# Two-layer hybrid decoder trunk with routed experts: ScalarE issues the w2 transfers of the expert stage

## The diff under test

The two functions on SyncE that issue the transfers of w2 are gone, and ScalarE issues them: both halves of step c right behind silu of step c, each behind the same value of `f_lo` as before. ScalarE now also reads the item's expert number into a register. SyncE keeps w1 and w3, with their waits as they were.

```diff
-        def load2(r, expert, c, w, raw_free):
-            n = w // (2 * P)
-            sp.wait_ge(f_lo, raw_free)
-            sp.dma_start(e_w2[:, r, 0:n], moe2[:, bass.ds(expert * (NCH * FK) + c * 4 + r * n, n), :]
-                         ).then_inc(e_loaded2[r], 16)
...
                           for q in range(4):
                               load13(q, expert, 1, WIDTH[1], done + FIRST_13[q])
-                          for r in range(2):
-                              load2(r, expert, 0, WIDTH[0], done + LAST_2[r])
                           with sp.Fori(2, STEPS - 1) as c:
                               for q in range(4):
                                   load13(q, expert, c, UFF, done + c * PER_STEP + (q + 1 - PER_STEP))
-                              for r in range(2):
-                                  load2(r, expert, c - 1, UFF, done + c * PER_STEP + (r + 5 - PER_STEP))
...
                           for q in range(3):
                               load13(q, following, 0, WIDTH[0], done + c * PER_STEP + q + 1)
-                          for r in range(2):
-                              load2(r, expert, c, WIDTH[c], done + c * PER_STEP + r + 5)
                           load13(3, following, 0, WIDTH[0], done + c * PER_STEP + 4)
...
                   def e_work(i, tokens):
-                      g0 = i * STEPS
+                      g0, done = i * STEPS, i * PER_ITEM
+                      expert = act.value_load(item[0:1, 1, bass.ds(i, 1)], min_val=0, max_val=NE - 1)
+
+                      def load2(c, w):
+                          n = w // (2 * P)
+                          first_step = isinstance(c, int) and c == 0
+                          for r in range(2):
+                              act.wait_ge(f_lo, done + LAST_2[r] if first_step else done + c * PER_STEP + (5 + r))
+                              act.dma_start(e_w2[:, r, 0:n], moe2[:, bass.ds(expert * (NCH * FK) + c * 4 + r * n, n), :]
+                                            ).then_inc(e_loaded2[r], 16)
...
                           fn(e_silu[:, 0, 0:w], bank[5][:, 0:w], ACT.Silu).then_inc(silu_out[0], 1)
+                          load2(c, w)
                           hi13(1, g0 + c + 1, w_next)
```

More of the change, by code:

```diff
@@ L612, in _ @@
                               load13(q, expert, c, WIDTH[c], done + (c - 1) * PER_STEP + q + 1)
-                          for r in range(2):
-                              load2(r, expert, c - 1, UFF, done + (c - 1) * PER_STEP + r + 5)
                           following = expert_of(i + 1)
```

## The computation

```python
def swiglu(h, w1, w3, w2):
    return (jax.nn.silu(h @ w1) * (h @ w3)) @ w2

def moe_ffn(h, w_router, w1, w3, w2):      # h: 512 tokens x 1024
    logits = (xt @ w_router).astype(jnp.float32)
    top_v, top_i = lax.top_k(logits, TOP_K)            # 2 of 8
    gates = jax.nn.softmax(top_v, axis=-1)
    ...
    def expert_block(args):
        xb, e = args
        return swiglu(xb, w1[e], w3[e], w2[e])         # 1024 -> 2816 -> 1024
    ...
    out = jnp.zeros((n_tok, d), h.dtype).at[tok_sorted].add(y_rows)
```

## Baseline

| | before |
|---|---|
| median of 3 runs | 2298.19 us |
| lowest, highest | 2291.94, 2304.77 us |
| profiled execution, its own time | 2299.12 us |
| its span | 2297.5 us |
| granted TensorE clock, mean of the span | 0.944 |
| PE busy | 2089.9 us (91%) |
| PE weight load busy | 1749.7 us (76%) |
| DVE busy | 1332.7 us (58%) |
| ACT busy | 1098.5 us (48%) |
| POOL busy | 225.7 us (10%) |
| DMA | 419.51 MB, mean 183 GB/s |

### Its profile

The page is one execution under the profiler, slowest core; times in us unless marked ns, Lnnn a source line. Parts: engine busy times, 40 slices in busy tenths (PEclk is TensorE's granted clock), DMA queues, the critical chain, the costliest instruction groups (busy, mean ns, idle before and its releaser), DMA issues.

```text
span 2297.5 us, 30731 instructions
## 1 busy us (share of the span) xinstructions
PE 2089.9 (91%) x10850; PEld 1749.7 (76%) x10851; DVE 1332.7 (58%) x1461; ACT 1098.5 (48%) x1244; POOL 225.7 (10%) x214
## 2 busy tenths in 40 slices
PE   6988986999999499888959999999999999999996
PEld 5975885888888389667948878878878878788785
DVE  4545553544544353465448765698866577655654
ACT  3442423433434333534227654577755476545543
POOL 2122001000100102310131000001010010000000
PEclk9997997999999689889959999999999999999998
DMA  8120027665663550200429975599975589854852
GB/s 187 60 65 1 1 74 275 210 204 171 200 202 129 101 139 29 65 1 1 175 91 357 323 274 188 172 390 338 387 280 204 197 303 328 301 183 161 289 183 66
DMA packets 237496, 419.51 MB, mean 183 GB/s; under 512 B 30996, under 2 KB 117088, under 8 KB 237408
## 3 DMA queue, kind: packets, MB, share of 16 engines
q1 hardware_dynamic: 231264, 405.73, 52.1%
q0 software_dynamic: 6144, 12.64, 2.4%
HBM read 407.48 MB, written 16.87 MB: 185 GB/s over the span
## 4 chain that ended last, share of the span: by engine, by line
PE 77%; DVE 9%; issue 5%; DMA 4%; ACT 4%; POOL 0%; DVEq 0%; ACTq 0%; SPq 0%; POOLq 0%
PE bank L900 19%; PE bank L901 18%; PE bank L902 18%; PE bank L1319 3%; PE bank L1320 3%; DMA b_e_w<-in_moe_w_dram 3%; DVE b_e_w_lo L2348 2%; PE bank L1086 2%; PE bank L1343 2%; PE bank L1344 2%; PE bank L1077 1%; PE bank L1009 1%; PE bank L1050 1%; ACT b_e_w_hi L1729 1%; PE bank L1068 1%
## 5 line engine op out<-in xcount | busy, mean ns | idle before, releaser
L2348 DVE TENSOR_TENSOR b_e_w_lo<-b_e_w,b_e_w_hi 128x2048 fp32r<-128x2048 f32 (+1 forms) x194 | 405.8, 2109 | 81.8 <-ACT b_e_w_hi L1729 81.3
L1729 ACT ACTIVATE b_e_w_hi<-b_e_w 128x2048 fp32r<-128x2048 f32 (+1 forms) x192 | 339.1, 1770 | 113.4 <-PE bank L902 75.2
L900 PE MATMUL bank<-b_e_w_hi,b_e_xT 128*128 128x512 f32 (+1 forms) x768 | 293.8, 383 | 10.9 <-DVE b_e_part L2383 8.5
L902 PE MATMUL bank<-b_e_w_hi,b_e_xT 128*128 128x512 f32 (+1 forms) x768 | 289.4, 377 | 0.0
L901 PE MATMUL bank<-b_e_w_lo,b_e_xT 128*128 128x512 f32 (+1 forms) x768 | 289.0, 376 | 0.0
L2354 DVE TENSOR_TENSOR b_e_w_lo<-b_e_w,b_e_w_hi 128x2048 fp32r<-128x2048 f32 (+1 forms) x96 | 202.4, 2108 | 47.3 <-ACT b_e_w_hi L1735 47.2
L1735 ACT ACTIVATE b_e_w_hi<-b_e_w 128x2048 fp32r<-128x2048 f32 (+1 forms) x96 | 170.3, 1774 | 81.5 <-PE bank L902 63.5
L900 PE MATMUL bank<-b_w_hi,b_hT_hi 128*128 128x256 f32 (+2 forms) x576 | 180.8, 314 | 2.8 <-DVE b_hT_lo L1854 2.8
L901 PE MATMUL bank<-b_w_lo,b_hT_hi 128*128 128x256 f32 (+2 forms) x576 | 181.0, 314 | 0.0
L900 PEld LDWEIGHTS bank<-b_e_w_hi,b_e_xT 128*128 128x128 f32 x768 | 146.7, 191 | 44.5 <-DVE b_e_w_lo L2348 10.2
L902 PE MATMUL bank<-b_w_hi,b_hT_lo 128*128 128x256 f32 (+2 forms) x576 | 180.2, 313 | 0.0
(11 more groups left out here) (413 smaller groups left out, 4053.8 us busy)
## 6 DMA issues: line engine op xcount, KB each, us to landing
b_e_w<-in_moe_w_dram SPq DMA_DIRECT2D x244, 1024.0 KB, 7.4
b_f_w<-in_ffn_w_dram SPq DMA_DIRECT2D x92, 512.0 KB, 5.0
b_e_w<-in_moe_w_dram SPq DMA_DIRECT2D x48, 512.0 KB, 4.0
b_f_w<-in_ffn_w_dram SPq DMA_DIRECT2D x23, 1024.0 KB, 4.8
b_w_raw<-in_w_in_dram SPq DMA_DIRECT2D x6, 1552.0 KB, 6.6
b_wo_raw<-in_w_out_dram SPq DMA_DIRECT2D x8, 1024.0 KB, 7.3
b_w_raw<-in_w_in_dram SPq DMA_DIRECT2D x4, 1560.0 KB, 8.4
b_w_raw<-in_w_in_dram SPq DMA_DIRECT2D x4, 1536.0 KB, 14.1
```

Source lines behind the costliest of these rows:

```text
L900: mm(dst, ah, bh, start=start, stop=False)
L902: return mm(dst, al, bh, start=False, stop=stop)
L1729: fn(e_w13_hi[:, q, :, 0:w], e_w13[:, q, :, 0:w], ACT.Copy).then_inc(f_hi, 1)
L2348: tt(e_w13_lo[:, q, :, 0:w], e_w13[:, q, :, 0:w], e_w13_hi[:, q, :, 0:w].bitcast(F32), ALU.subtract).then_inc(f_lo, 1)
```

## Expected

The prediction took TensorE to bound the stage. ScalarE's issues mostly fit into idle time, and 12 us of waits for VectorE, about two thirds absorbed, gave 2298 + 4 = 2302 us, range 2287 to 2322.

## On the chip

| | before | after |
|---|---|---|
| median | 2297.89 us (9 runs) | 2310.24 us (9 runs) |
| lowest, highest | 2291.94, 2304.77 us | 2303.19, 2317.78 us |
| profiled execution, its own time | 2299.12 us | 2315.47 us |
| granted clock, mean | 0.944 | 0.940 |

The account below looks back on a forecast made before the run.

Parts of the forecast that it names:

- TensorE bounds the stage, little can be won: Expert stage: TensorE busy 142.61 of 145 us in a large item; some 20 us of idle TensorE over eight items.
- SyncE's transfers of w1 and w3 start hardly earlier, w2's a little later or at the same time: SyncE's waits for w1/w3 stay unchanged, so these start hardly earlier; w2 a little later, in small items about the same time.
- ScalarE's two issues a step cost 373 ns each and fit into idle time: On ScalarE, 0.75 us a step, 36 us over 48 steps, mostly fitting into its idle time (busy 74.17 of 102 us).
- A new tie: ScalarE sits out VectorE's second half of w2: Before q1's high part in small items: 0.5 us lost per step, 12 us over 24 steps, about two thirds absorbed.
- The sum, 4 us: Whole kernel: 2298 + 4 = 2302 us, the 4 being what is added to the time before.
- the half per cent that was held likeliest: Whole kernel: a time within 0.5% of before, chance 0.53; slower by over 0.5% had 0.30.
- The strongest other side, that w1 and w3 no longer queue behind w2: Next step's silu and gate come earlier, half of TensorE's 20 us idle goes: 2287 us; faster by over 0.5%, chance 0.17.

## Review

### Why the time came out 12 us longer

The main cause is the order in which the transfers land in the small items, the ones of up to 128 rows, where the DMA engines are 98 to 99% busy. A step needs the four quarters q0 to q3 of w1 and w3 and then the two halves of w2. At the opening of a small item w2, on its queue of its own, now goes out 1.4 us ahead of q3 in two of the last three such items, instead of behind it; in the other one it goes out 0.5 us behind q3 and its first half lands 2.8 us ahead of it. At the first of these openings q3 takes 12.2 us to land instead of 5.5. ScalarE works in a fixed order, q3 first, and stands idle 6.6 to 7.0 us, though half of w2 lands before q3 does; its longest wait for a quarter of w1/w3 before was 2.7 us, and for w2 3.7. VectorE's low part of q3 and the freed buffers behind it come later, the DMA engines run dry (99% busy to 94%), and TensorE waits 3.7, 2.9 and 3.9 us at the three openings, where its longest wait before was 1.6.

TensorE pays twice. Over the last seven of the eight items it was idle 29.4 us before and 35.4 after, and busy 943.9 us before and 951.3 after for the same matmuls, at a mean granted clock of 0.99 and 0.98. Right behind the wait of 3.7 us, for one, 3.4 us of full work ran at 1.2 GHz.

That a late q3 suffices is shown by a kernel with one queue that sends q3 behind w2 in three of the six steps, with no new wait of ScalarE: it was slower by 1.26% (1.08 to 1.44). A kernel with the first step's w2 back on SyncE, and w2 of the second step issued 2.4 and 3.6 us later relative to q3, so that w2 no longer came in ahead of it, gave 1.0007 (0.9991 to 1.0023). So a second queue and issuing on ScalarE cost nothing measurable by themselves. That kernel also took ScalarE's waits for VectorE away, so it does not tell these from the late q3.

The Trainium skill, "DMA: Bandwidth & Descriptors", section "Queues, rings and completion order", states that a DMA engine takes packets in turn from the queues that have work. The traces agree where w2 overtakes a q3 on the other queue: with only the first step's w2 put back on SyncE, a w2 transfer issued 6 us behind q3 landed in 8.5 us, and q3 took 18.6.

Point by point:

- *TensorE bounds the stage, little can be won.* Right for the items of more than 128 rows (170.30 and 170.29 us for the first), and as to what could be won: the best order of transfers tried gained 10 us. What could be lost was left out. The idle time counted was that of TensorE alone, and its clock was put at nothing; 7.4 of 13.5 us were busy time at a lower clock.
- *SyncE's transfers of w1 and w3 start hardly earlier, w2's a little later or at the same time.* This is the step that failed. At the opening of the first small item read, q3 did start as before, 1.3 us behind the write-out of the item ahead of it, but w2 started 2.0 us earlier by the same measure, ahead of q3. And the step asked when transfers start, not in what order they land: q3 went from 5.5 to 12.2 us.
- *ScalarE's two issues a step cost 373 ns each and fit into idle time.* Right: they take 379 ns, and the kernel that issues w2 later on ScalarE shows no measurable cost (1.0007).
- *A new tie: ScalarE sits out VectorE's second half of w2.* Right in kind: 28.1 us in 16 waits, none before. The forecast was 12 us over 24 steps, of which 4 remain when two thirds are absorbed. With the waits alone, and all transfers left on SyncE, it was 5.6 us of waiting and a cost of 0.12% (-0.03 to 0.27), 1.9 us between the medians, which does not exclude the 4. Together with late transfers the wait is larger and counts: in kernels with the first step's w2 back on SyncE, issuing w2's second half behind the high part of q1 took this wait from 19.5 to 6.9 us and the ratio from 1.0076 to 1.0046, 6.5 us between the medians, though it moved that issue a little too.
- *The sum, 4 us.* Too small by a factor of three: 12.4 us were measured, and the time of 2310.24 us lies beyond the half per cent that was held likeliest. It lies within 2287 to 2322 us because that range is wide; the sum has no term for a late q3 or for the clock. To that extent the range was met by luck.
- *The strongest other side, that w1 and w3 no longer queue behind w2.* The reverse happened: w2 no longer queues behind them, and lands first.

What stays open is the split of the 12.4 us between the late q3 and ScalarE's wait for VectorE in the changed kernel itself. Each can make the other longer, and no run held one fixed while the other stayed as it was. The trace ties TensorE's three long waits to q3, and in the kernel with w2's second half issued later, where only 6.9 us of the other wait were left, a loss of 0.46% remained, so q3 is the larger part as far as is known. Putting only the first step's w2 back on SyncE did not help (1.0076): its q3 landed fast again, and the q3 of the next step was overtaken instead, 18.6 us.

### What to carry to other kernels

When the DMA engines are full, one queue in order of need is a schedule: in every kernel here with one queue for these weights, none was overtaken. Before moving a stream to a second queue, ask which transfer in flight it will overtake and whether the consumer's program takes that one first. Look also at the head of the one queue: here the wait for q3's buffer, which comes free last, held back two w2 transfers. Put ahead of q3 in the same queue, in the first step of an item, they went out 19 and 14 us earlier against the end of the item before, and the kernel became faster by 0.52% (0.35 to 0.69). And count a wait of TensorE with what its clock does behind it: over half of the time lost in seven items here was busy time.

### What the runs showed of the hardware

ScalarE's queue issued the w2 transfers of an item's first step at 1482.46 us, ahead of the silu that stands before them in the program, which began at 1485.21: the issue did not wait for the engine's work before it. It is also how w2 came to start ahead of q3, which SyncE issued at 1483.84.

The granted clock of TensorE stood at 0.50 (1.2 GHz) in the 3.4 us from 1501.80 in the changed kernel. TensorE had waited 3.73 us until 1500.45 and done 1.3 us of matmuls since.

Two queues together moved no more than one while the engines were busy: 343 GB/s at 94% after, 361 GB/s at 99% before, in the first of the small items read. The Trainium skill, on its main page "Trainium Kernel Development and Optimization", section "Key Constraints", says that transfers issued from several engines interleave on the same DMA engines and save only issue time; the rate agrees.
